# A conformer and attention layer with experts: half of the output projection in three rounded products

## Chip, cores and metric

The kernel runs on one core of a Trainium2 chip. The metric is the device time of one execution in microseconds; the kernel before takes 561.22 us (median of 3 runs, 561.11 to 561.43). Its engines are TensorE (PE in the profile, with its weight loads as PEld), VectorE (DVE), ScalarE (ACT), GpSimd (POOL) and SyncE (SP), whose queue issues nearly all DMA transfers.

## What is computed

One step of a one-layer encoder on two streams: 528 tokens of a prompt (16 learned tokens and 512 frames) and 32 tokens of a running stream, all of width 1024. Only the middle and the end matter here:

```python
h = rmsnorm(x, g_mix)
a_val, a_gate, q, k, v = jnp.split(h @ w_in, ...)
u = a_val * jax.nn.sigmoid(a_gate)
a_out = jax.nn.silu(layernorm(causal_dwconv(u_hist, conv_w, conv_b), ln_g, ln_b))   # convolution: 512 channels
b_out = head_rmsnorm(stick_breaking(q, k_all, v_all, q_start), g_sb)                # attention: 8 heads x 64
x = x + jnp.concatenate([a_out, b_out], axis=-1) @ w_out                            # output projection, 1024 x 1024
x = x + hier_moe(rmsnorm(x, g_ffn), ...)    # each token: 2 of 32 experts, weights 1024x512 and 256x1024 each
y = rmsnorm(x, g_final)
```

All of it is fp32.

## The kernel before

The tokens lie in 5 chunks of rows: four of 128 (chunks 0 to 3) and a short one of 64 (chunk 4: the last 16 prompt tokens, 16 columns that stand for nothing, 32 stream tokens). The program of each engine is written out by hand in order; the engines meet at semaphores. The stages are the input projection (to about 144 us), attention together with the last convolution taps (to about 218 us), the output projection and the choice of experts (to about 312 us), the experts (to about 525 us), and the last norm.

**Attention's end.** The last four attention steps (`NQ - NI` to `NQ - 1`) have 512 keys each. In each ACT takes the sigmoids of the scores (`shares`), copies the weights of two steps ago out of PSUM (`copy_weights`), and DVE scans and multiplies. PE turns the weights around and multiplies them with the values; `mean`, the turning of the output and then the projection follow on it.

**Output projection.** `mixt` holds the mixed rows turned around: 8 blocks `k` of 128 channels, 0 to 3 from the convolution, 4 to 7 from attention. `wout` is `w_out` in the same 8 blocks. `project(c, ks, ns)` multiplies, for chunk `c`, the blocks `ks` with halves `ns` of 512 output columns; for full chunks one fp32 product is one line of code and two matmul instructions of 512 columns. Attention's blocks of chunks 0 to 2 are done first (`LATE[0:4]`); after `turn_co` (which turns the convolution's state) come the convolution's blocks of chunks 0, 1 and 2 (`LATE[4:]`), then all of chunk 3 and of the short chunk, whose two column halves stand side by side in the array: half `n` is written to partitions 64n to 64n+63 of PSUM bank `OUT_BANK[c] + n`. Between these, PE turns the normed rows of finished chunks around (`turn_h2`) and computes the router's logits (`logits`).

**Behind it.** `residual(c)` on DVE waits for `res_done` (chunk `c` projected) and adds it to `x`; ACT sums squares, POOL takes the root, DVE scales (`normed_h2`), SP stores the rows to `h2_dram`. The choice of experts (`choose`, `place_at`, `places`, `entries` on DVE, `positions` and `table` on PE) ends in a table of rows; POOL's `gather(0)` then fetches the rows of the first two experts from `h2_dram`, and pairs of experts follow, 16 in all.

**Expert weights.** Each expert `e` has an inner matrix of 2 MB (`load_wi`) and an outer of 1 MB (`load_one_wo`), in 7 slots each; a slot is loaded again when its pair is done. Some slots lie over memory of the earlier stages: slot 0 of both kinds over columns 12288 to 18431 of `big` (`wi` slot 0 and `wo` slot 0). SP's order is written by hand. It loads 2, 3 and some outer ones, waits for `mixa_ready` (the convolution's mixed rows are in `mixt`), loads 0 and 1, stores four chunks of `h2`, loads 4 when all chunks are projected (`res_done` at 5), stores the last chunk, loads 6, and then waits for `gather(0)` to have landed (`gathered[0]`) before it loads 5 and the rest.

**Rounded tiles.** `sb_rounded` gives tiles of TensorE's rounded fp32 type over the memory of the tile that follows (`big_r` over `big`, `low_r` over `low`, `cw_r` over `cw`). The input projection already uses them: a matrix is split into a high part (a copy into the rounded type) and a low part (the difference), and one product becomes three, high x high, low x high and high x low. Each of the three is one matmul instruction.

## Time and profile before

| | |
|---|---|
| median of 3 runs | 561.22 us |
| the profiled execution, its own time | 562.51 us |
| span of its profile | 560.8 us |
| PE busy | 507.7 us, 91% of the span |
| DVE, ACT, POOL busy | 267.4, 165.8, 146.3 us |
| read from HBM | 136.29 MB |
| DMA, moved on the mean | 266 GB/s; 415 to 428 GB/s in the slices from 322 to 518 us |

The profile is of one execution. Its page gives the busy time of the engines, the span in 40 slices, the DMA queues, the chain of work that ended last, and the costliest groups of instructions by line. The trace behind it answers queries: a timeline of one engine, all instructions of a line with their shortest, median and longest duration, and the busy time of each engine in chosen windows with the clock granted to PE (1.00 is 2.4 GHz, 0.50 is 1.2 GHz) and the busy share of the 16 DMA engines. Starts are in us from the span's start. A window's columns are: window, length, then for each engine its busy us and instructions, then PE's clock, the DMA share and GB/s.

### The profile page before, as it was taken

Reading aid. Unit: us, or ns where it says so; the run is one execution under the profiler, and the core shown is the slowest. Engines: PE = TensorE matmul, PEld = TensorE weight load, DVE = VectorE, ACT = ScalarE, POOL = GpSimd, SP = SyncE. Lnnn points to the kernel's source line nnn. Section 1 sums busy time; section 2 is a strip of 40 time slices with the busy share of each in tenths; the row PEclk is TensorE's granted clock in tenths of the full one; section 3 lists DMA queues with packets and bytes.
Section 4 is the critical chain, followed back from the end, with each engine's and each line's share of the span. In section 5 each row is a group of like instructions: output and inputs, shape, how many; then the busy total and the mean of one; then the engine's idle time right before and its main releaser. Section 6 shows DMA issues by size and latency. Waiting matters only on the chain.

```text
span 560.8 us, 7885 instructions
## 1 busy us (share of the span) xinstructions
PE 507.7 (91%) x3147; PEld 320.5 (57%) x3148; DVE 267.4 (48%) x471; ACT 165.8 (30%) x280; POOL 146.3 (26%) x143
## 2 busy tenths in 40 slices
PE   5999999999979889999997999999999678798993
PEld 5679999999847567545556634344434223333330
DVE  1870788999578897225668422111111111111157
ACT  4422555554476784032112011111111110111122
POOL 3002699998210102101021202111211110111003
PEclk9999999999979999999996899999999998999997
DMA  8902855500523602599117799999999999999994
GB/s 290 246 12 61 279 158 175 195 0 1 196 76 122 226 1 49 203 429 406 58 56 302 272 415 425 421 428 419 422 421 420 425 426 424 423 418 421 393 345 164
DMA packets 44763, 148.93 MB, mean 266 GB/s; under 512 B 7124, under 2 KB 23532, under 8 KB 36279
## 3 DMA queue, kind: packets, MB, share of 16 engines
q1 hardware_dynamic: 40263, 139.63, 64.3%
q0 software_dynamic: 4464, 8.80, 4.2%
q8 instruction: 25, 0.41, 0.3%
q14 instruction: 11, 0.09, 0.1%
HBM read 136.29 MB, written 19.59 MB: 278 GB/s over the span
## 4 chain that ended last, share of the span: by engine, by line
PE 61%; DMA 20%; DVE 9%; issue 4%; SPq 4%; ACT 1%; POOL 1%; DVEq 0%; POOLq 0%; ACTq 0%
PE ps L949 18%; DMA big<-in_w_expert_out 13%; PE ps L1166 10%; PE ps L1348 9%; PE ps L1373 5%; DMA cw<-h_dram,low 4%; PE ps L914 3%; DVE ps L1928 3%; SPq L628 2%; PE ps L1069 2%; PE ps L1329 2%; DMA y_dram<-cw,low 1%; PE ps L1017 1%; DMA big<-y_dram 1%; PE ps L902 1%
## 5 line engine op out<-in xcount | busy, mean ns | idle before, releaser
L2230 DVE TENSOR_TENSOR low<-low,ps 128x256 f32<-128x256 f32 x16 | 6.7, 422 | 173.2 <-ACT low L1700 173.2
L1348 PE MATMUL ps<-big,low 128*64 128x512 f32 x320 | 85.0, 593 | 3.7 <-issue 2.3
L949 PE MATMUL ps<-cw_r 128*128 128x280 f32 x256 | 72.3, 292 | 0.0
L949 PE MATMUL ps<-low_r,cw_r 128*128 128x280 f32 x256 | 72.2, 292 | 0.0
L949 PE MATMUL ps<-cw_r,big_r 128*128 128x280 f32 x256 | 72.1, 291 | 0.0
L1851 DVE SCALAR_TENSOR_TENSOR ps<-low,cwt,ps 128x590 f32<-128x590 f32 x80 | 66.9, 837 | 2.8
L1373 PE MATMUL ps<-big,low 128*64 128x512 f32 x160 | 46.9, 629 | 11.5 <-DMA big<-in_w_expert_out 4.6
L1166 PE MATMUL ps<-cw,low 128*128 128x512 f32 x128 | 56.6, 595 | 0.0
L1348 PEld LDWEIGHTS ps<-big,low 128*64 128x64 f32 x320 | 29.8, 137 | 46.0 <-issue 45.9
L734 POOL TENSOR_TENSOR big<-big 128x590 f32<-128x590 f32 x36 | 46.9, 1304 | 3.3
L949 PEld LDWEIGHTS ps<-cw_r 128*128 128x128 f32 x256 | 47.2, 188 | 0.4 <-issue 0.4
L949 PEld LDWEIGHTS ps<-cw_r,big_r 128*128 128x128 f32 x256 | 47.3, 188 | 0.0
L949 PEld LDWEIGHTS ps<-low_r,cw_r 128*128 128x128 f32 x256 | 47.2, 188 | 0.0
L1711 ACT ACTIVATE cw<-ps,low 128x1024 f32<-128x1024 f32 x16 | 17.8, 1115 | 98.1 <-PE ps L1373 98.1
L1348 PE MATMUL ps<-low 128*64 128x512 f32 x128 | 42.3, 593 | 0.2 <-issue 0.2
L814 POOL DMA_INDIRECT y_dram<-cw,low x15 | 15.1, 1009 | 101.7 <-ACT cw L1711 96.6
L802 POOL DMA_INDIRECT cw<-h_dram,low x16 | 16.6, 1035 | 94.1 <-PE ps L1329 82.5
L1166 PEld LDWEIGHTS ps<-cw,low 128*128 128x128 f32 x128 | 23.7, 190 | 26.8 <-issue 26.8
L1700 ACT ACTIVATE low<-ps 128x256 f32<-128x256 f32 x16 | 6.2, 384 | 108.5 <-PE ps L1348 108.5
L712 POOL TENSOR_TENSOR stat<-stat,nhalf 128x1 f32<-128x1 f32 (+2 forms) x16 | 15.3, 957 | 83.9 <-DVE stat L2075 32.6
L724 POOL TENSOR_TENSOR big_r<-big,cw_r 128x1024 fp32r<-128x1024 f32 x13 | 31.2, 2400 | 11.6 <-ACT cw_r L1494 11.6
L1373 PEld LDWEIGHTS ps<-big,low 128*64 128x64 f32 x160 | 14.8, 144 | 31.3 <-issue 31.3
(274 smaller groups left out, 816.7 us busy)
## 6 DMA issues: line engine op xcount, KB each, us to landing
big<-in_w_expert_in SPq DMA_DIRECT2D x16, 2048.0 KB, 20.6
big<-in_w_expert_out SPq DMA_DIRECT2D x20, 1024.0 KB, 26.1
big<-in_w_in SPq DMA_DIRECT2D x20, 512.0 KB, 5.3
low<-in_w_expert_out SPq DMA_DIRECT2D x8, 1024.0 KB, 31.5
low<-in_w_expert_in SPq DMA_DIRECT2D x4, 2048.0 KB, 23.3
cw<-in_w_expert_in SPq DMA_DIRECT2D x4, 2048.0 KB, 27.2
low<-in_w_expert_in SPq DMA_DIRECT2D x4, 1536.0 KB, 22.5
big<-in_w_expert_in SPq DMA_DIRECT2D x6, 1024.0 KB, 32.4
```

Of the source, the lines that this page charges most:

```text
L712: pool.tensor_tensor(t, t, nhalf[0:t.shape[0], :].broadcast_to(list(t.shape)), ALU.pow).then_inc(rstd_ready, 1)
L724: pool.tensor_tensor(w_lo[j % WSLOTS], win[j % WSLOTS], w_hi[j % HSLOTS].bitcast(F32), ALU.subtract).then_inc(w_lo_ready, 1)
L734: pool.tensor_tensor(conv[:, i, :], t, conv[:, i, :], ALU.add).then_inc(pool_tap_done, 1)
L802: pool.indirect_dma_start(out=xg_of(g), out_offset=None, in_=h2_dram, in_offset=bass.IndirectOffsetOnAxis(ap=rows_of[:, g, 0:1].bitcast(U3 ...
L914: mm = pe.matmul(ps[:, 4 + c % 2, :], h[:, k, cols], wts[:, k, :], start=m == 0 and k == 0, stop=m == 2 and k == KD - 1, skip_group_check= ...
L949: return pe.matmul(ps[:, proj_bank(j) + half, 0:PROJ], w[:, k, :], h[:, k, cols], start=first, stop=last, skip_group_check=True)
L1166: mm = pe.matmul(ps[0:w, OUT_BANK[c] + n, :], mixt[:, k, P * c:P * c + w], wout[:, k, 512 * n:512 * n + 512], start=k == LATE[0], stop=k = ...
L1348: mm = pe.matmul(ps[TILE * half:TILE * half + TILE, gu_bank(g), :], xt[:, k, TILE * half:TILE * half + TILE], wi_at(2 * g + half, k), star ...
L1373: mm = pe.matmul(ps[TILE * half:TILE * half + TILE, 4 + m, :], gact_t[:, k, TILE * half:TILE * half + TILE], wo[(2 * g + half) % WO_SLOTS] ...
L1711: act.activation((yg_end if g == PAIRS - 1 else yg[b]).rearrange("p (m n) -> p m n", m=2), ps[:, 4:6, :], ACT.Copy, scale=tab[:, g, 2:3]). ...
L1851: ins = dve.scalar_tensor_tensor(acc, src, w, acc, ALU.mult, ALU.add)
L1928: dve.tensor_tensor_scan(k, k, nones[:, 0:1].broadcast_to([P, n]), carry[:, a:a + 1] if cached else 1.0, ALU.mult, ALU.max).then_inc(left_ ...
```

## The change

The convolution's half of the projection (blocks 0 to 3) is made of three rounded products; attention's half stays fp32. ACT writes the gated rows to a new place (`gated`); DVE splits them into `mixa_hi` and `mixa_lo`, block by block, and the short chunk's 64 columns into `mixa_end`, high and low side by side. ACT copies blocks 0 to 3 of `wout` into rounded high parts `wa_hi`, one in each of the last four attention steps; POOL subtracts to get the low parts `wa_lo`, between its third and fourth `head_root`. In the short chunk one matmul takes high and low of `mixa_end` together (128 columns of the array) with `wa_hi`, a second takes the high part with `wa_lo`; the result of each column half then lies in two groups of 64 partitions of one bank, and DVE adds both. `wa_hi` and `mixa_lo` lie over the slots 0 of the expert weights, so SP loads these later.

```diff
-        big_r = sb_rounded("big_r", 14336)
+        big_r = sb_rounded("big_r", 18432)
...
+        wa_hi = big_r[:, 12288:16384].rearrange("p (k n) -> p k n", k=NI)
+        wa_lo = cw_r[:, 0:4096].rearrange("p (k n) -> p k n", k=NI)
+        gated = part(19008, NI * COLS).rearrange("p (i t) -> p i t", i=NI)
+        mixa_hi = low_r[:, 0:NI * COLS].rearrange("p (k t) -> p k t", k=NI)
+        mixa_lo = big_r[:, 16384:18432].rearrange("p (k t) -> p k t", k=NI)
+        mixa_end = low_r[:, 6656:7168].rearrange("p (k h t) -> p k h t", k=NI, h=2)
...
-            sp.wait_ge(mixa_ready, NI)
-            load_wi(0)
-            load_one_wo(0)
+            sp.wait_ge(ht_lo_ready, NC + NI + 1)
+            load_wi(1)
             store_small()
-            load_wi(1)
             sp.wait_ge(small_stored, 16 * 8)
             load_one_wo(1)
             for c in range(NC):
                 if c == 4:
                     sp.wait_ge(res_done, NC)
-                    load_wi(4)
+                    load_wi(0)
                 sp.wait_ge(h2_ready, c + 1)
                 sp.dma_start(h2_dram[P * c:P * c + ROWS[c], :], h2[c % 2][0:ROWS[c], :]).then_inc(h2_stored[c % 2], 16)
+            load_wi(4)
+            load_one_wo(0)
             load_wi(6)
...
-            for g in range(len(groups)):
+            for g in range(3):
+                head_root(g)
+            for k in range(NI):
+                pool.wait_ge(w_hi_ready, WV_PARTS + 16 + k + 1)
+                pool.tensor_tensor(wa_lo[:, k, :], wout[:, k, :], wa_hi[:, k, :].bitcast(F32), ALU.subtract).then_inc(w_lo_ready, 1)
+            for g in range(3, len(groups)):
                 head_root(g)
...
                     if k < NI and c == 0:
-                        pe.wait_ge(mixa_ready, k + 1)
+                        pe.wait_ge(ht_hi_ready, NC + k + 1)
+                        pe.wait_ge(ht_lo_ready, NC + k + 1)
+                        pe.wait_ge(w_hi_ready, WV_PARTS + 16 + k + 1)
+                        pe.wait_ge(w_lo_ready, WV_PARTS + 16 + k + 1)
...
+                def factors(k):
+
+                    cols = slice(P * c, P * c + w)
+                    if k >= NI:
+                        return ((mixt[:, k, cols], wout),)
+                    return ((mixa_hi[:, k, cols], wa_hi), (mixa_lo[:, k, cols], wa_hi), (mixa_hi[:, k, cols], wa_lo))
+
                 if w < P:
-                    for k in ks:
+
+                    pe.wait_ge(ht_lo_ready, NC + NI + 1)
+                    for k in range(NI):
+                        for n in ns:
+                            half = slice(512 * n, 512 * n + 512)
+                            pe.matmul(ps[:, OUT_BANK[c] + n, :], mixa_end[:, k].rearrange("p h t -> p (h t)"), wa_hi[:, k, half],
+                                      start=k == 0, stop=False, skip_group_check=True)
+                            pe.matmul(ps[0:w, OUT_BANK[c] + n, :], mixa_end[:, k, 0, :], wa_lo[:, k, half],
+                                      start=False, stop=False, skip_group_check=True)
+                    for k in range(NI, KD):
...
-                        mm = pe.matmul(ps[0:w, OUT_BANK[c] + n, :], mixt[:, k, P * c:P * c + w],
-                                       wout[:, k, 512 * n:512 * n + 512], start=k == LATE[0], stop=k == LATE[-1],
-                                       skip_group_check=True)
+                        for m, (h, wts) in enumerate(factors(k)):
+                            mm = pe.matmul(ps[0:w, OUT_BANK[c] + n, :], h,
+                                           wts[:, k, 512 * n:512 * n + 512], start=k == LATE[0], stop=k == LATE[-1] and m == 2,
+                                           skip_group_check=True)
...
+                if q == NQ - NI:
+                    act.wait_ge(wout_loaded, 16)
+                    act.wait_ge(sums_ready, 1)
+                if NQ - NI <= q < NQ:
+                    k = q - NQ + NI
+                    act.copy(wa_hi[:, k, :], wout[:, k, :]).then_inc(w_hi_ready, 1)
...
-            act.wait_ge(ko_stored[1], 16 * 2)
-            act.wait_ge(ko_stored[2], 16 * 2)
             act.wait_ge(norm_ready, 2)
             for i in range(NI):
-                act.activation(mixt[:, i, :], yc[:, i, :], ACT.Silu, bias=vt[:, 16 + i:17 + i],
+                act.activation(gated[:, i, :], yc[:, i, :], ACT.Silu, bias=vt[:, 16 + i:17 + i],
...
             copy_co(0)
             copy_co(1)
+            dve.wait_ge(ko_stored[1], 16 * 2)
+            dve.wait_ge(ko_stored[2], 16 * 2)
+            for i in range(NI):
+                dve.wait_ge(mixa_ready, i + 1)
+                dve.tensor_copy(mixa_hi[:, i, :], gated[:, i, :]).then_inc(ht_hi_ready, 1)
+                dve.wait_ge(ht_hi_ready, NC + i + 1)
+                dve.tensor_tensor(mixa_lo[:, i, :], gated[:, i, 0:512], mixa_hi[:, i, 0:512].bitcast(F32),
+                                  ALU.subtract).then_inc(ht_lo_ready, 1)
...
-                        dve.tensor_tensor(x[0:w, c, cols], x[0:w, c, cols], ps[w * n:w * n + w, OUT_BANK[c] + n, :], ALU.add).then_inc(x2_ready, 1)
+                        link(dve.tensor_tensor(x[0:w, c, cols], x[0:w, c, cols], ps[0:w, OUT_BANK[c] + n, :], ALU.add))
+                        dve.tensor_tensor(x[0:w, c, cols], x[0:w, c, cols], ps[w:2 * w, OUT_BANK[c] + n, :], ALU.add).then_inc(x2_ready, 1)
```

`link` makes DVE wait until the instruction has ended.

How the instructions stand at three places. On ACT, the attention steps `NQ - 2` and `NQ - 1` before, from the copy of the step before them on (`ps` is PSUM; the 128x512 activations are sigmoids, and the one that waits for `onorm_ready` squares the output of an earlier group):

```order
L1607 COPY big<-ps 128x1024 [waits av_done,w_turned]
L1625 ACTIVATE big<-ps 128x512 [waits onorm_ready,av_done]
L1597 ACTIVATE big<-ps 128x512 [waits w_turned,z_ready]
L1598 ACTIVATE ps<-ps 128x512
L1597 ACTIVATE big<-ps 128x512
L1598 ACTIVATE ps<-ps 128x512
L1607 COPY big<-ps 128x1024 [waits av_done,w_turned] x3
```

and the same place in the change (`cw` is where `wout` lies):

```order
L1638 COPY big<-ps 128x1024 [waits av_done,w_turned]
L1678 CAST big_r<-cw 128x1024
L1656 ACTIVATE big<-ps 128x512 [waits onorm_ready,av_done]
L1628 ACTIVATE big<-ps 128x512 [waits w_turned,z_ready]
L1629 ACTIVATE ps<-ps 128x512
L1628 ACTIVATE big<-ps 128x512
L1629 ACTIVATE ps<-ps 128x512
L1638 COPY big<-ps 128x1024 [waits av_done,w_turned]
L1678 CAST big_r<-cw 128x1024
L1638 COPY big<-ps 128x1024 [waits av_done,w_turned] x2
```

A cast stands ahead of the last sigmoids and another between the last three copies.

On DVE, before, from the layer norm's product (`L1914`) over the copies of the turned state (`L1997`) to the first `residual`:

```order
L1914 TENSOR_TENSOR big<-ps,big 128x4x512 [waits devsq_ready,spread_done]
L1914 TENSOR_TENSOR big<-ps,big 128x4x64
L1997 COPY big<-ps 30x512 [waits co_turned] x2
L2051 TENSOR_TENSOR x<-x,ps 128x1024 [waits res_done,router_loaded]
L2137 TENSOR_SCALAR low<-low 128x5 [waits zero_ready]
```

and in the change:

```order
L2032 COPY big<-ps 30x512 [waits co_turned] x2
L2077 CAST low_r<-big 128x576 [waits mixa_ready,ko_stored2,ko_stored1]
L2079 TENSOR_TENSOR big_r<-big,low_r 128x512 [waits ht_hi_ready]
L2077 CAST low_r<-big 128x576 [waits mixa_ready]
L2079 TENSOR_TENSOR big_r<-big,low_r 128x512 [waits ht_hi_ready]
...
L2081 CAST low_r<-big 128x4x64
L2083 TENSOR_TENSOR low_r<-big,low_r 128x4x64 [waits ht_hi_ready]
L2098 TENSOR_TENSOR x<-x,ps 128x1024 [waits res_done,router_loaded]
```

The ten instructions of the split stand behind the copies of the state, which wait for PE.

On SP, before, from the wait for the convolution's rows to the wait for the first gather (`128x4096` is an inner matrix, `128x2048` an outer one; slot 0 is the first):

```order
L576 DMA big<-in_w_expert_in 128x4096 [waits mixa_ready]
L581 DMA big<-in_w_expert_out 128x2048
L565 DMA out_4<-big 30x512 [waits co_ready]
L566 DMA out_7<-big 30x512
L576 DMA big<-in_w_expert_in 128x4096
L581 DMA big<-in_w_expert_out 128x2048 [waits small_stored]
L605 DMA h2_dram<-low 128x1024 [waits h2_ready] x4
L576 DMA low<-in_w_expert_in 128x4096 [waits res_done]
L605 DMA h2_dram<-low 64x1024 [waits h2_ready]
L576 DMA cw<-in_w_expert_in 128x4096
L574 DMA low<-in_w_expert_in 128x3072 [waits gsub_ready,h2_stored1,gathered0,h2_stored0,logit_done]
```

and in the change:

```order
L582 DMA big<-in_w_expert_in 128x4096 [waits ht_lo_ready]
L571 DMA out_4<-big 30x512 [waits co_ready]
L572 DMA out_7<-big 30x512
L587 DMA big<-in_w_expert_out 128x2048 [waits small_stored]
L609 DMA h2_dram<-low 128x1024 [waits h2_ready] x4
L582 DMA big<-in_w_expert_in 128x4096 [waits res_done]
L609 DMA h2_dram<-low 64x1024 [waits h2_ready]
L582 DMA low<-in_w_expert_in 128x4096
L587 DMA big<-in_w_expert_out 128x2048
L582 DMA cw<-in_w_expert_in 128x4096
L580 DMA low<-in_w_expert_in 128x3072 [waits gsub_ready,h2_stored1,gathered0,h2_stored0,logit_done]
```

One inner and one outer matrix have moved from ahead of the stores to between `res_done` and the wait for the first gather.

## Rows read from the trace of the kernel before

**Rows 1.** The page's first part: busy us, share of the span, instructions.
```profile
PE 507.7 (91%) x3147; PEld 320.5 (57%) x3148; DVE 267.4 (48%) x471; ACT 165.8 (30%) x280; POOL 146.3 (26%) x143
```

**Rows 2.** A window inside the expert stage; columns as told above.
```profile
350.00:400.00 50.00, 46.98 (x232) 20.12 (x230) 7.40 (x13) 5.99 (x8) 7.59 (x9) 1.00 1.01 422
```

**Rows 3.** Timeline of SP's queue: start us, us, queue, line, transfer.
```profile
292.58 0.34 SPq L576 DMA_DIRECT2D low<-in_w_expert_in  x1
297.85 0.52 SPq L605 DMA_DIRECT2D h_dram<-low  x1
298.41 0.59 SPq L576 DMA_DIRECT2D cw<-in_w_expert_in  x1
311.88 0.80 SPq L574 DMA_DIRECT2D low<-in_w_expert_in  x2
```

**Rows 4.** Windows of 1 us between the last projection and the first gather.
```profile
294.00:295.00 1.00, 1.00 (x10) 0.87 (x8) 0.88 (x1) 1.00 (x4) 0.41 (x1) 1.00 0.60 147
...
307.00:308.00 1.00, 1.00 (x11) 0.86 (x8) 0.71 (x5) 0.98 (x4) 0.00 (x0) 0.50 0.00 0
...
310.00:311.00 1.00, 1.00 (x7) 1.00 (x6) 0.47 (x4) 0.00 (x0) 0.94 (x1) 0.50 0.66 168
311.00:312.00 1.00, 1.00 (x6) 1.00 (x6) 0.00 (x0) 0.00 (x0) 0.00 (x0) 0.50 0.47 95
```

**Rows 5.** Chain of work that ended last: start us, us, engine, line, instructions.
```profile
24.22 5.54 PE ps L914 x24
...
243.08 13.73 PE ps L1166 x32
...
285.52 7.04 PE ps L1157 x32
```

**Rows 6.** ACT's cast of a weight block by line; timeline of ACT and PE, attention's end.
```profile
L1494 ACT CAST cw_r<-big x16: 1037/1052/1066, 22.0 to 126.5; 128x1024 fp32r<-128x1024 f32 x16
...
199.05 0.60 ACT L1597 ACTIVATE big<-ps 128x512 f32<-128x512 f32 x1 [0.61 <-PE ps L1020]
...
203.37 0.60 ACT L1597 ACTIVATE big<-ps 128x512 f32<-128x512 f32 x1 [1.50 <-PE ps L1020]
...
207.09 0.60 ACT L1597 ACTIVATE big<-ps 128x512 f32<-128x512 f32 x1 [0.20 <-PE ps L1020]
...
210.27 1.06 PE L1054 MATMUL ps<-ident,big 128*128 128x128 f32 x8 [0.60 <-ACT big L1607]
```

**Rows 7.** POOL: the subtraction of a weight block by line; the fourth head root.
```profile
L724 POOL TENSOR_TENSOR big_r<-big,cw_r x13: 2382/2399/2421, 53.2 to 130.2; 128x1024 fp32r<-128x1024 f32 x13
...
214.38 0.24 POOL L760 TENSOR_SCALAR stat_h<-stat_h 128x8 f32<-128x8 f32 x1 [17.62 <-DVE stat_h L1968]
```

**Rows 8.** DVE: the state's copies; cast and subtraction of 1024 columns by line.
```profile
242.68 1.27 DVE L1997 COPY big<-ps 30x512 f32<-30x512 f32 x2 [4.74 <-PE ps L1139]
...
L1783 DVE CAST cw_r<-low x4: 678/694/696, 19.8 to 33.0; 128x1024 fp32r<-128x1024 f32 x4
...
L1795 DVE TENSOR_TENSOR low_r<-low,cw_r x4: 1218/1226/1228, 22.7 to 33.7; 128x1024 fp32r<-128x1024 f32 x4
```

**Rows 9.** Timeline: the first and the last chunk's residual on DVE, the first gather on POOL.
```profile
250.06 1.22 DVE L2051 TENSOR_TENSOR x<-x,ps 128x1024 f32<-128x1024 f32 x1 [6.10 <-PE ps L1166]
...
292.58 1.40 DVE L2056 TENSOR_TENSOR x<-x,ps 64x512 f32<-64x512 f32 x2 [0.71 <-PE ps L1157]
...
308.29 1.30 POOL L802 DMA_INDIRECT cw<-h_dram,low  x1 [11.32 <-DVE low L2177]
```

**Rows 10.** All 16 gathers of the expert stage, from issue to landing.
```profile
DMA to landing us min/median/max: 3.4/10.0/11.3
```

**Rows 11.** Windows of PE alone in the attention stage: busy us, PE's clock, DMA share.
```profile
160.00:162.00 2.00, 0.95 (x20) 0.99 0.02 4
162.00:164.00 2.00, 1.18 (x16) 0.50 0.00 0
...
168.00:170.00 2.00, 2.00 (x22) 0.80 0.03 8
```

More of the change, by code:

```diff
@@ L1149, in ready @@
                     if k < NI and c == 0:
-                        pe.wait_ge(mixa_ready, k + 1)
+                        pe.wait_ge(ht_hi_ready, NC + k + 1)
+                        pe.wait_ge(ht_lo_ready, NC + k + 1)
+                        pe.wait_ge(w_hi_ready, WV_PARTS + 16 + k + 1)
+                        pe.wait_ge(w_lo_ready, WV_PARTS + 16 + k + 1)
                     elif k == NI:
                         pe.wait_ge(mixb_ready, mixed(c))
-                if w < P:
-                    for k in ks:
+                def factors(k):
[3 more added lines that the diff above has]
+                    return ((mixa_hi[:, k, cols], wa_hi), (mixa_lo[:, k, cols], wa_hi), (mixa_hi[:, k, cols], wa_lo))
+                if w < P:
+                    pe.wait_ge(ht_lo_ready, NC + NI + 1)
[7 more added lines that the diff above has]
+                    for k in range(NI, KD):
                         for n in ns:
                             mm = pe.matmul(ps[w * n:w * n + w, OUT_BANK[c] + n, :], mixt[:, k, P * c:P * c + w],
-                                           wout[:, k, 512 * n:512 * n + 512], start=k == LATE[0], stop=k == LATE[-1],
+                                           wout[:, k, 512 * n:512 * n + 512], start=False, stop=k == KD - 1,
                                            skip_group_check=True)
@@ L1165, in project @@
                             ready(k)
-                        mm = pe.matmul(ps[0:w, OUT_BANK[c] + n, :], mixt[:, k, P * c:P * c + w],
-                                       wout[:, k, 512 * n:512 * n + 512], start=k == LATE[0], stop=k == LATE[-1],
-                                       skip_group_check=True)
+                        for m, (h, wts) in enumerate(factors(k)):
+                            mm = pe.matmul(ps[0:w, OUT_BANK[c] + n, :], h,
+                                           wts[:, k, 512 * n:512 * n + 512], start=k == LATE[0], stop=k == LATE[-1] and m == 2,
+                                           skip_group_check=True)
                 if ks[-1] == LATE[-1] and ns[-1] == 1:
@@ L2037, in _ @@
             copy_co(1)
+            dve.wait_ge(ko_stored[1], 16 * 2)
[6 more added lines that the diff above has]
+                                  ALU.subtract).then_inc(ht_lo_ready, 1)
+            dve.tensor_copy(mixa_end[:, :, 0, :], gated[:, :, 512:COLS]).then_inc(ht_hi_ready, 1)
+            dve.wait_ge(ht_hi_ready, NC + NI + 1)
+            dve.tensor_tensor(mixa_end[:, :, 1, :], gated[:, :, 512:COLS], mixa_end[:, :, 0, :].bitcast(F32),
+                              ALU.subtract).then_inc(ht_lo_ready, 1)
             def wide(t, n):
```

## The prediction

> **What bounds the kernel now.** I read the page's busy times first: PE is busy 91% of the span [rows 1], so shorter matmuls look like time. The windows say that this holds only up to the experts: inside the expert stage the 16 DMA engines are busy throughout and move 422 GB/s [rows 2]; there the weights are the limit, and PE's work is cover. What an earlier stage is worth is therefore what it does to the moment from which that stream runs without a gap. SP's queue shows the moment: the load at 311.88 is the one that waits for the first gather to have landed [rows 3]. Ahead of it the DMA engines stood still (share 0.00 at 307) until the gather's own data from 310 on [rows 4]. So the end follows the landing of `gather(0)`: it moves with it one for one, unless the stream has gaps later, and the windows show none. The chain of waits up to there runs through PE's projection [rows 5], then over DVE and POOL to the gather at 308.29 [rows 9]. I follow that chain through the change.
>
> **ACT's four casts.** A weight block of 128x1024 took 1.05 us to cast [rows 6]. The first two fall into ACT's waits of 0.61 and 1.50 us for PE's scores [rows 6]. The third stands ahead of the last sigmoids, where ACT waited only 0.20: 1.05 less 0.20 and some 0.15 of overlap between instructions makes them 0.7 late. DVE has the step before still to scan, but the copy behind these sigmoids is late too, and at 210.27 PE waits for just that copy (0.60 idle, released by ACT) [rows 6]; from there PE is busy without a gap into the projection. The fourth cast stands before a copy that waits for PE anyway. Bounds: 0 (PE would have waited otherwise) to 1.1 (one whole cast). I take **+0.7**, the row nearest to it being ACT's own short wait.
>
> **POOL's four subtractions.** 2.40 us each [rows 7], each behind its cast; the last cast ends about 211.8, so the last subtraction ends about 214.3, when the fourth head root started (214.38) [rows 7]. Nothing is added; if ACT were a microsecond later still, that root, and PE's turning of the output behind it, would be late by as much.
>
> **Fewer matmul cycles.** An fp32 product of 512 columns cost 13.73 us / 16 = 0.858 us (32 instructions, two for a product) [rows 5]. The rounded matmul of the same shape in the input projection cost 5.54 / 24 = 0.231 us [rows 5], weight loads hidden; three cost 0.693. That is 0.165 less in each of 4 chunks x 4 blocks x 2 halves = 32 products: **-5.3**. In the short chunk, 7.04 us for all [rows 5], attention's half stays 3.52; the convolution's becomes 16 matmuls that cannot stand side by side, 16 x 0.231 = 3.7 instead of 3.52: **+0.2**.
>
> **The wait for the split.** DVE splits behind the copies of the state, which ended at 242.68 + 1.27 = 243.95 [rows 8]. A block takes a cast of 576 columns, 0.694 x 576/1024 = 0.39, and a subtraction of 512, 1.226 / 2 = 0.61 [rows 8], with the handover 1.03; the four are ready at 245.0, 246.0, 247.0 and 248.1. PE started these blocks at 243.08 [rows 5]. Now its first column half ends 0.7 after the fourth block, at 248.8, the second 2.8 later at 251.6; before, it was 243.08 + 6.87 = 249.95. So chunk 0 ends 1.65 later although its own products are 1.3 shorter: the wait costs 3.0. Its residual, at 250.06 [rows 9], moves by the same 1.65, and PE, only 0.3 late after chunk 1, waits some 0.3 more for the rows of chunk 0: **+3.3** together. The later chunks keep their gain, for DVE's work there starts when PE has projected. The wait is in the program order; its bounds (2.5 to 3.8) come from the handovers alone.
>
> **The short chunk's second add.** Two adds of 64x512 took 1.40 us [rows 9]; now there are four, one after the other, and the squares, the root and the last rows' store all wait: **+1.4**, with nothing beside it, since ACT turns to its next copies only behind these squares.
>
> Up to the issue of `gather(0)` that is 0.7 - 5.3 + 0.2 + 3.3 + 1.4 = **+0.3**. What the projection gains is given back before the table is made.
>
> **Slots 0, loaded later.** The end of the projection, R, was 285.52 + 7.04 = 292.56 [rows 5] and moves by -1.1 (all terms but the adds). The last rows' store came 5.3 after R (297.85) [rows 3] and now comes 6.7 after. Behind it stood one matrix of 2 MB; now 2 + 1 + 2 MB, with the store 5.5 MB, 13.05 us at 422 GB/s [rows 2], after some 1.6 us of start (the load issued at 292.58 moved only 147 GB/s at 294) [rows 3, 4]. So the queue empties at R + 21.4. The gather is issued at R + 15.7 + 1.4 = R + 17.2; its data began 1.7 after its issue and it landed 3.6 after [rows 3, 4, 9]. At R + 18.9 it thus meets 2.5 us of weights. In the expert stage, under full load, a gather took 10.0 us (median; 3.4 the shortest) [rows 10]: 1.13 us of DMA time (0.66 + 0.47) [rows 4] spread over some 7.6, a share of one seventh. So 0.35 of it is moved during the 2.5 us and 0.8 behind them: landing at R + 22.8 instead of R + 20.8, **+2.0**. Bounds: 0 (the weights are through) to 3 (the queue drains at 385 GB/s). I take 2.0, since the loaded gathers are the nearest rows.
>
> The Trainium skill, "DMA: Bandwidth & Descriptors", section "Queues, rings and completion order", says that each DMA engine goes round robin between its queue rows, a packet at a time. By that the gather would have every other turn and land about 1.1 late, not 2.0, and the sum would be 562.6. The 10.0 us of this trace speak against equal turns.
>
> The sum against the profiled execution: 562.51 + 0.3 + 2.0 = 564.8. The runs shown have their median at 561.22, 1.29 lower, so the forecast is 561.22 + 2.3 = **563.5 us**. A measurement of this kernel can tell about 0.2%, 1.1 us, from no change.
>
> **Rivals.** (B) *The gather isn't held up.* If the weights are through before it, or it passes between them in turns, the last term is 0 to 1.1: 561.5 to 562.6, mostly not slower. It decides at R + 19: is the queue still full? For it: the margin is only 2.5 us. Against: 5.5 MB behind the store need 13 us at the best rate of the trace. (C) *PE's clock falls during the split.* At 162 us the granted clock went from 1.00 to 0.50 after PE had been busy 0.95 of 2 us, and it was back only in the window at 168 [rows 11]. During the split PE is idle for two microseconds and then busy 0.7 of each 1.03. If the clock falls there, some 2.5 to 6.5 us of projection run at half speed: 1.2 to 3.2 more, 564.7 to 566.7. For it: PE is idle there about as much as ahead of 162. Against: those were short matmuls, these are full ones. (D) *The clock holds while the experts are chosen.* At 307 PE ran at 0.50 [rows 4]; if the moved work keeps it at 1.00, up to 2 us of table and logits go, and with a gather that isn't held up the time is 559.5 to 561.0. Against: the adds leave PE idle for longer, not shorter.
>
> **How the numbers follow.** Forecast, 562.6 to 564.5: 0.45 (0.04 of it within 0.2%). B: 0.27 (0.22 within, 0.05 slower). C: 0.18, slower. D: 0.10 (0.06 faster, 0.04 within). So faster 0.06, same 0.30, slower 0.64. The range runs from a little under B's low end, 561.0 (the gain and the casts may each be off by 0.3), to C's upper end, 566.6; it leaves out D and little else.
>
> **What the profile of the changed kernel would show.** Casts of 1.05 us on ACT between the sigmoids, and the projection starting 0.7 later; three matmuls of 0.231 us for a product; PE idle about 2 us after it has turned the state, then waiting at each of three more blocks; the first residual near 252.4; the last chunk's near 291.5, four adds of 0.7; `gather(0)` issued near 308.6 with the DMA share at 1 when its data start, and the load behind it near 314.2. If that load is at 312.3 or earlier, the term of the slots is wrong; if the first residual is not late, the wait is; if the granted clock shows 0.50 between 245 and 260, C holds. And if the end doesn't move with that load, my reading that the experts are bound by their weights is wrong.

## The result and the profile after

The changed kernel takes 571.29 us (median; its runs lie between 569.71 and 575.03), the kernel before, run beside it, 561.33 (561.11 to 561.55). The ratio is 1.019 [1.014, 1.024]: about 10 us slower, where 563.5 was forecast with a range up to 566.6. The direction was right, the size far off. The profiled execution took 570.66 us (span 568.9; before 562.51 and 560.8).

The two moments on which the prediction rests, on SP's queue (start, length, engine, line; L582 `load_wi`, L587 `load_one_wo`, L609 the store of h2):

```profile
293.85 0.34 SPq L582 DMA_DIRECT2D big<-in_w_expert_in  x1
300.56 0.51 SPq L609 DMA_DIRECT2D h_dram<-low  x1
...
302.41 0.45 SPq L582 DMA_DIRECT2D cw<-in_w_expert_in  x1
318.17 0.80 SPq L580 DMA_DIRECT2D low<-in_w_expert_in  x2
```

R, the end of the projection, shows as the load of `wi(0)` at 293.85, against 292.58 in [rows 3]: +1.3, where -1.1 was forecast. The first gather has landed at 318.17, against 311.88: +6.3, where +2.3 was forecast. The last matrix that SP's queue holds ahead of that landing is `wi(6)`, issued at 302.41. The DMA view of 285 to 330 tells how long it and the gathers took from issue to landing (the last number), ahead of that the packets and MB of SP's queue (q1) and of POOL's (q0):

```profile
q1 hardware_dynamic: 1306, 11.89, 69.0%
q0 software_dynamic: 432, 0.66, 3.9%
...
cw<-in_w_expert_in SPq DMA_DIRECT2D x1, 2048.0 KB, 15.2
...
cw<-h_dram,low POOLq DMA_INDIRECT x3, 6.3
```

So `wi(6)` landed at 317.6, and the gather half a microsecond behind it. On PE (L1197 `project`, L1263 `logits`, L1360 `turn`, L1379 `gate_up`):

```profile
219.59 7.03 PE L1197 MATMUL ps<-cw,low 128*128 128x512 f32 x16
...
245.97 0.47 PE L1197 MATMUL ps<-big_r,low_r 128*128 128x512 f32 x1 [2.07 <-DVE low_r L2077]
...
248.73 0.63 PE L1197 MATMUL ps<-big_r 128*128 128x512 f32 x1
249.16 0.63 PE L1197 MATMUL ps<-cw_r,low_r 128*128 128x512 f32 x1
...
274.00 0.80 PE L1197 MATMUL ps<-big_r,low_r 128*128 128x512 f32 x1
...
298.49 3.25 PE L1263 MATMUL ps<-low 128*128 128x36 f32 x16 [2.15 <-ACT low L1696]
...
318.13 1.10 PE L1360 MATMUL ps<-ident,cw 128*128 128x128 f32 x8 [1.90 <-DMA cw<-h_dram,low]
...
321.41 9.44 PE L1379 MATMUL ps<-big,low 128*64 128x512 f32 x32
```

The wait for the split is there (2.07 us), and behind it matmuls start 0.43 us apart (248.73, 249.16) rather than 0.23. The first pair of experts takes 9.44 us; in the kernel before it took 7.09. The kernel before, where the projection begins and at its first pair:

```profile
218.77 7.03 PE L1166 MATMUL ps<-cw,low 128*128 128x512 f32 x16
...
314.88 7.09 PE L1348 MATMUL ps<-big,low 128*64 128x512 f32 x32
```

The windows of the changed kernel show PE's clock in both places, and the DMA engines (columns: window, length, busy us and instructions of PE, PEld, DVE, ACT, POOL, then clock, DMA share, GB/s):

```profile
247.00:248.00 1.00, 0.93 (x3) 0.48 (x3) 0.96 (x3) 0.00 (x0) 0.00 (x0) 0.84 1.05 442
248.00:251.00 3.00, 3.00 (x8) 2.24 (x8) 1.76 (x5) 0.00 (x0) 0.00 (x0) 0.50 0.94 330
...
316.00:317.00 1.00, 0.23 (x2) 0.04 (x1) 0.00 (x0) 0.00 (x0) 0.00 (x0) 1.00 0.71 259
317.00:318.00 1.00, 0.00 (x0) 0.00 (x0) 0.00 (x0) 0.00 (x0) 0.00 (x0) 1.00 0.11 41
318.00:319.00 1.00, 0.87 (x8) 0.86 (x8) 0.00 (x0) 0.00 (x0) 0.00 (x0) 1.00 0.00 0
319.00:320.00 1.00, 1.00 (x22) 0.85 (x20) 0.74 (x1) 0.00 (x0) 0.00 (x1) 0.68 0.99 197
...
331.00:332.00 1.00, 1.00 (x10) 0.83 (x8) 0.42 (x1) 0.28 (x1) 0.00 (x0) 1.00 0.67 180
```

Two things to see. The DMA engines ran nearly dry at 317, and `wi(6)` and the gather landed within the next 1.2 us. And at 331, behind the slow first pair, the stream of weights ran partly dry again (180 GB/s), since the next loads wait for that pair's slots. The end of the span moved by 8.1, more than the landing.

DVE has the first residual at 254.04 ([rows 9]: 250.06) and the short chunk's four adds of 0.7 us, and POOL issues `gather(0)` at 311.77 ([rows 9]: 308.29); POOL's fourth head root is not held up by the subtractions ([rows 7]):

```profile
254.04 1.22 DVE L2098 TENSOR_TENSOR x<-x,ps 128x1024 f32<-128x1024 f32 x1 [4.21 <-PE ps L1197]
...
293.86 0.68 DVE L2103 TENSOR_TENSOR x<-x,ps 64x512 f32<-64x512 f32 x1 [0.74 <-PE ps L1187]
...
296.00 0.69 DVE L2104 TENSOR_TENSOR x<-x,ps 64x512 f32<-64x512 f32 x1
```

```profile
214.58 0.24 POOL L766 TENSOR_SCALAR stat_h<-stat_h 128x8 f32<-128x8 f32 x1 [0.27 <-DVE stat_h L2003]
...
311.77 1.30 POOL L813 DMA_INDIRECT cw<-h_dram,low  x1 [12.09 <-DVE low L2225]
```

### The profile page after: what moved, and what is told of

Its sections match the earlier page's. It is cut to its first block, busy times and chain, and to the rows that moved or that the text cites. A ratio compares the mean times of both kernels' runs of the same rounds, so it can differ in the third digit from the quotient of the medians.

```text
span 568.9 us, 7979 instructions
## 1 busy us (share of the span) xinstructions
PE 508.9 (89%) x3179; PEld 330.8 (58%) x3180; DVE 274.8 (48%) x483; ACT 169.4 (30%) x284; POOL 156.3 (27%) x147
## 4 chain that ended last, share of the span: by engine, by line
PE 60%; DMA 22%; DVE 7%; SPq 4%; issue 3%; ACT 2%; POOL 1%; DVEq 0%; POOLq 0%; ACTq 0%
PE ps L960 17%; DMA big<-in_w_expert_out 12%; PE ps L1379 9%; PE ps L1197 8%; DMA cw<-h_dram,low 5%; PE ps L1404 5%; PE ps L925 3%; SPq L634 2%; DMA big<-y_dram 2%; PE ps L1080 2%; PE ps L1360 2%; DVE ps L1963 2%; PE ps L1263 1%; DMA y_dram<-cw,low 1%; PE ps L1065 1%
## 5 line engine op out<-in xcount | busy, mean ns | idle before, releaser
L1379 PE MATMUL ps<-big,low 128*64 128x512 f32 x320 | 87.4, 610 | 5.2 <-issue 3.9
L1379 PEld LDWEIGHTS ps<-big,low 128*64 128x64 f32 x320 | 29.9, 141 | 49.6 <-issue 49.6
L1379 PE MATMUL ps<-low 128*64 128x512 f32 x128 | 42.3, 593 | 0.5 <-issue 0.5
L718 POOL TENSOR_TENSOR stat<-stat,nhalf 128x1 f32<-128x1 f32 (+2 forms) x16 | 15.7, 986 | 82.7 <-DVE stat L2123 28.5
L1963 DVE TENSOR_TENSOR_SCAN ps<-ps,negs 128x128 f32<-128x128 f32 (+4 forms) x36 | 26.2, 752 | 11.8 <-ACT ps L1624 10.0
L1379 PE MATMUL ps<-cw,low 128*64 128x512 f32 x64 | 28.2, 593 | 1.3 <-issue 1.3
## 6 DMA issues: line engine op xcount, KB each, us to landing
low<-in_w_expert_in SPq DMA_DIRECT2D x4, 2048.0 KB, 21.4
```

Of the source, the lines that this page charges most:

```text
L718: pool.tensor_tensor(t, t, nhalf[0:t.shape[0], :].broadcast_to(list(t.shape)), ALU.pow).then_inc(rstd_ready, 1)
L1379: mm = pe.matmul(ps[TILE * half:TILE * half + TILE, gu_bank(g), :], xt[:, k, TILE * half:TILE * half + TILE], wi_at(2 * g + half, k), star ...
L1963: dve.tensor_tensor_scan(k, k, nones[:, 0:1].broadcast_to([P, n]), carry[:, a:a + 1] if cached else 1.0, ALU.mult, ALU.max).then_inc(left_ ...
```

## Experiments

All times are medians; the kernel before, run beside each group, had 562.0 (e1 to e8, e9 to e11) and 561.6 (e12).

| run | us | ratio to before |
|---|---|---|
| e1: before, SP's new order alone | 567.66 | 1.010 [1.008, 1.012] |
| e2: new, split ahead of the state's copies | 567.56 | 1.012 [1.009, 1.015] |
| e3: new, chunk 3's copy ahead of the squares | 570.57 | 1.015 [1.013, 1.017] |
| e4: new, more filling matmuls | 568.78 | 1.014 [1.011, 1.017] |
| e5: new, `wi(6)` behind the gather's issue | 573.86 | 1.023 [1.018, 1.029] |
| e6: before, no filling matmuls ahead of the experts | 564.20 | 1.004 [1.003, 1.006] |
| e7: new, mends and all loads behind the gather's issue | 571.81 | 1.016 [1.012, 1.020] |
| e8: e1 with 28 filling matmuls | 565.65 | 1.006 [1.005, 1.008] |
| e9: new, casts earlier | 569.61 | 1.014 [1.012, 1.015] |
| e10: new, mended, SP's order kept | 563.03 | 1.002 [1.001, 1.004] |
| e11: e10 without the gap in SP's queue | 560.10 | 0.996 [0.995, 0.998] |
| e12: before with e11's fillers and swap | 563.23 | 1.003 [1.002, 1.004] |

**e1: the loads alone.**

```diff
-            load_wi(0)
-            load_one_wo(0)
-            store_small()
             load_wi(1)
+            store_small()
...
-                    load_wi(4)
+                    load_wi(0)
...
+            load_wi(4)
+            load_one_wo(0)
             load_wi(6)
```

> The kernel before with one change: SP's order of the new kernel (wi(1) alone behind the mixed rows; wi(0) where wi(4) was; wi(4) and wo(0) behind the last store of h2, ahead of wi(6)). All arithmetic is as before. Theory (the loss has three parts: the wait for the split, low clock, late slots): the gather lands 2 to 3 us later, nothing ahead of R changes, so 563.5 to 566.5, the upper end if the first pair of experts then runs at clock 0.50 as in the new kernel. Rival 1 (the late slots alone are the cause): about 570. Rival 2 (the slots cost nothing, because in the new kernel the table, not the queue, sets the gather): 561 to 562.

567.66, at the upper end and a little over: 5.6 us lost with not one instruction of the arithmetic changed. SP, then PE (L1329 `turn`, L1348 `gate_up`), then the windows around the landing:

```profile
292.32 0.34 SPq L576 DMA_DIRECT2D big<-in_w_expert_in  x1
...
316.40 0.80 SPq L574 DMA_DIRECT2D low<-in_w_expert_in  x2
```

```profile
316.36 1.97 PE L1329 MATMUL ps<-ident,cw 128*128 128x128 f32 x8 [3.71 <-DMA cw<-h_dram,low]
...
320.65 8.33 PE L1348 MATMUL ps<-big,low 128*64 128x512 f32 x32
```

```profile
313.00:314.00 1.00, 0.00 (x0) 0.00 (x0) 0.00 (x0) 0.00 (x0) 0.00 (x0) 1.00 0.83 312
314.00:315.00 1.00, 0.00 (x0) 0.00 (x0) 0.00 (x0) 0.00 (x0) 0.00 (x0) 1.00 0.24 90
315.00:316.00 1.00, 0.00 (x0) 0.00 (x0) 0.00 (x0) 0.00 (x0) 0.00 (x0) 1.00 0.05 16
```

The gather was issued at 308.03, 15.7 after R, yet landed at 316.4, 8.3 us later and 2 us after the DMA share had gone. The last matrix, `wi(6)`, had landed only 0.3 us before it (316.1). PE then ran its turn and the first part of the first pair, up to 323, at 0.50. Landing minus the load at R is 24.1 here; in the new kernel 24.3, in e2 24.4, in e3 24.6, in e4 24.5, in e8 24.2, in e9 24.4, in e10 24.7, although these gathers were issued between 15.7 and 18.2 us after R. In the kernel before it was 19.3. In all of those with the new order the gather landed 0.1 to 0.6 us behind `wi(6)`. So with the new order SP's queue sets the landing, and the choice of experts, with the second add in it, has slack.

**e2: the split's place.**

```diff
-            copy_co(0)
-            copy_co(1)
             dve.wait_ge(ko_stored[1], 16 * 2)
...
                               ALU.subtract).then_inc(ht_lo_ready, 1)
+            copy_co(0)
+            copy_co(1)
```

> The new kernel with DVE's split of the gated rows moved ahead of its two copies of the state. Theory: the blocks are ready at about 240.8, 241.9, 243.0 and 244.1, when PE comes to them at 243.9; PE's idle 2 us and the clock of 0.50 at 248 to 251 go, the first residual moves from 254.0 to about 249.6, R from 293.8 to 289.5 to 291 (PE then waits some 1.4 us for the first rows), and the whole run gains 3 to 4.5 us: 567 to 568.5. Rival (the time is set behind R, by the logits at the low clock and the first pair): R moves by as much, but the end by under 1.5 us: 570 to 571.

567.56, 3.7 less than the new kernel, as the theory had it (the executions lay between 565.5 and 570.4, so the 3.7 is rough). PE goes from its transposes straight into the rounded matmuls:

```profile
242.58 1.04 PE L1150 MATMUL ps<-ident,low 128*30 128x128 f32 x8
243.37 0.48 PE L1197 MATMUL ps<-big_r,low_r 128*128 128x512 f32 x1
```

R comes at 288.93, 4.9 earlier. The clock at the split was 1.00 in the profiles of all four kernels with the split ahead (e2, e7, e10, e11), and 0.50 for some 3.4 us in four of the five with it behind (the new kernel, e4, e5, e9; not e3).

**e3: the logits of chunk 3.**

```diff
-            sumsq_x2(4)
             copy_h2t(3)
+            sumsq_x2(4)
```

> The new kernel with one swap on ACT: the copy of chunk 3's turned rows (copy_h2t(3)) ahead of the squares of the short chunk. PE's logits of chunk 3 then start at about 296, not 298.5, at clock 1.00, so they end at 298 rather than 301.8. Theory (the second add hurts by holding up that copy and so the clock): the table is ready 1.3 to 3.5 us earlier, the gather is issued at 308.3 to 310.5; but SP's queue is full until about 317, so it lands at most 1.5 us earlier, and the first pair still runs at 0.50: 569.5 to 570.5. Rival (the chain of the choice sets the end one for one): 567.5 to 568.5.

570.57, at the upper edge of what was expected: the logits ran at full clock right away, but the end hardly moved, because the queue sets the landing. The profiled execution, the slowest of four (574.16), showed something else. PE's wait of 1.23 us for ACT at 210, which the casts have doubled ([rows 6]: 0.60), was here followed by the low clock:

```profile
211.00:212.00 1.00, 1.00 (x6) 1.00 (x7) 0.97 (x3) 0.69 (x1) 0.23 (x1) 0.54 0.00 0
212.00:217.00 5.00, 5.00 (x23) 4.71 (x22) 2.26 (x3) 1.01 (x1) 4.04 (x3) 0.50 0.00 0
```

The projection began 3.1 us later than in the profile of the new kernel. That happened in two of the six profiles with these casts (e3, e7).

**e4: the clock from R on.**

```diff
-WARM = 12
+WARM = 28
...
-            busy(6)
+            busy(14)
...
+            busy(3)
             logits(4)
...
+            busy(6)
             positions(4)
```

> The new kernel with more filling matmuls on PE (busy): 14 for 6 ahead of the logits of chunk 3, 3 ahead of those of chunk 4, 6 ahead of positions(4), and 28 for 12 while the gather is awaited. Theory (low clock is a cause of its own): the granted clock stays at 1.00 from 293 to the first pair, which takes 7.1 rather than 9.4 us; the stream of weights no longer runs dry at 331 to 333; the gather is issued near 309 but still meets the full queue: 566.5 to 568.5. Rival 1 (only the wait for the queue counts): 570 to 571.5, whatever the clock. Rival 2 (the fillers themselves hold up the logits): over 571.

568.78, 0.3 over what was expected; the executions lay between 566.0 and 571.1, so the size is not sharp. In the profile the first pair took 7.09 us, and the stream had no gap at 330 to 333. There the gather landed 5.5 later than before, but the span was only 3.4 longer.

**e5: an order for the gather.**

```diff
+            pool.sem_inc(issued, 1)
             gather(1)
...
+            sp.wait_ge(issued, 1)
             load_wi(6)
```

> The new kernel with one change of SP's order: the load of wi(6) is issued only when POOL has issued gather(0). In the new kernel and in e1 to e4 the gather landed 24.1 to 24.6 us after the load issued at R, whether it was issued 15.7 or 17.9 us after R, 1.2 to 2.3 us after the DMA share had gone. Theory (a gather lands only when all that was queued before it is through): with 2 MB fewer ahead of it the queue is empty at R + 18.5, so the gather, issued at R + 18, lands at about R + 21.5, the load behind it is issued near 315.4 instead of 318.2, and the end gains 1 to 3 us (wi(6) has still to be moved): 568 to 570.5. Rival (weights and gather share the engines in turns, and what is queued behind the gather takes from it as well): landing still at R + 23.5 or later, 571 or more.

573.86, slower than the new kernel. The edit did not give the order that it was made for: SP's load went out at 310.51, 0.2 ahead of the row of POOL's gather at 310.72, so the theory was not tested. The gather landed behind that load:

```profile
310.51 0.33 SPq L583 DMA_DIRECT2D cw<-in_w_expert_in  x1
319.17 0.80 SPq L581 DMA_DIRECT2D low<-in_w_expert_in  x2
```

```profile
310.72 1.30 POOL L815 DMA_INDIRECT cw<-h_dram,low  x1 [11.32 <-DVE low L2228]
```

The queue was nearly empty then (share 0.40 in the window at 310), and still the gather needed 8.4 us: the 2 MB issued 0.2 us ahead of it landed 8.4 us after their issue too, at 318.9. The rival's numbers came (landing 25.6 after R, over 571), but not by its condition, since the load was not behind the gather.

**e6: the clock of the first pair by itself.** In the kernel before, `WARM = 12` became `WARM = 0`.

> The kernel before without the 12 filling matmuls that PE does while it awaits the first gather; nothing else. PE is then idle for some 4.5 us ahead of the first pair. Theory (the clock of the first pair is a cause of its own): the gather lands at the same time, but the first pair runs at clock 0.50 for most of its length, 9 to 9.5 us instead of 7.1, the stream of weights gets a gap near 325, and the end moves by 2 to 4 us: 563.5 to 565.5. Rival (the experts are bound by their weights, so a slow first pair is hidden): 561 to 562.

564.20, as expected. The gather landed 0.4 later; the first pair ran at half clock up to 321, some 5 of its 9.7 us, and the stream got its gap:

```profile
316.50 9.68 PE L1348 MATMUL ps<-big,low 128*64 128x512 f32 x32
```

```profile
325.00:326.00 1.00, 1.00 (x6) 0.14 (x2) 0.00 (x0) 0.00 (x0) 0.00 (x0) 1.00 0.23 90
326.00:327.00 1.00, 1.00 (x10) 0.85 (x8) 0.36 (x1) 0.38 (x1) 0.00 (x0) 1.00 0.06 25
```

**e7: everything together, wrongly.** The edits of e2, e3 and e5, with fillers as in e10 (18 ahead of the experts), and further:

```diff
-            sp.wait_ge(gathered[0], 16)
             load_wi(5)
```

> The new kernel with all suspected causes taken away together: split ahead of the copies of the state; the copy of chunk 3's turned rows ahead of the squares of the short chunk; filling matmuls after the logits of chunk 3 (9), ahead of those of chunk 4 (3), of positions(4) (6), and 18 for 12 while the gather is awaited; wi(6), wi(5) and wo(4) issued right behind the gather's issue, no longer behind its landing. Theory (nothing else is wrong with the change): R at about 289, gather issued at R + 15.5, landed at R + 20, no gap in the stream of weights from R on; 7 MB instead of 4 to move behind R but 4 us of idle DMA fewer than in the kernel before: 556.5 to 560. Rival (the change costs something that was not found): 562 or more.

571.81, far over the 556.5 to 560 expected. With 5 MB issued at 309.0 to 310.4, beside the gather (309.25), the landing came at 319.57, 10.3 us after the issue. That is the 10.0 us of [rows 10], and it was in the middle of the queue, which lasted to 325: 2.4 us behind `wi(6)`, issued 0.2 us ahead of the gather, and 2 to 7 us ahead of the loads issued 0.3 us and more behind it. So here the loads behind the gather seem to have delayed it as well; the wait of SP for the landing, which I had taken away, keeps them out. The clock also fell at 211, as in e3.

**e8: e1 with the clock held.** `WARM = 28` in e1.

> The kernel of e1 (the kernel before with the new order of SP alone, 567.7) with 28 filling matmuls for 12 while the gather is awaited. Theory (of the 5.6 us that e1 lost, some 2 are the late landing and 3 to 4 the first pair at clock 0.50 and the gap that it leaves in the stream): gather lands as in e1, R + 24; first pair in 7.1 us; 563.5 to 565. Rival (the landing alone counts): 566.5 to 568.

565.65, 0.65 over the expected band, 2.0 less than e1. The first pair took 7.09 us, the gap was gone, the landing was as late as in e1 (316.74). So of the 5.6 us of e1 some 3.7 are the late landing, and 2.0 the low clock that follows on it.

**e9: the casts.**

```diff
-                if NQ - NI <= q < NQ:
-                    k = q - NQ + NI
+                if q in CASTS:
+                    k = CASTS.index(q)
...
+            CASTS = (NQ - 5, NQ - 4, NQ - 3, NQ - 1)
```

> The new kernel with ACT's four casts one after the steps NQ-5, NQ-4, NQ-3 and NQ-1 instead of NQ-4 to NQ-1, so that none stands ahead of the last sigmoids. In two of the six profiles of kernels with the casts (e3 and e7) PE's clock was at 0.50 from 211.5 to 217.5, behind its wait of 1.23 us for ACT at 210, and the projection began at 222.7 instead of 219.6. Theory (that wait, 0.60 in the kernel before, lets the clock fall in some executions and makes most of the spread of the new kernel, 569.7 to 575): the wait is back at about 0.6, the projection begins at 218.8 to 219.0, the clock is 1.00 there in every profile; 569 to 570.5, no run over 572. Rival (the spread comes from the split and from the stages behind it): same median less 0.7, runs to 574 as before.

569.61, with all four executions between 569.35 and 570.58: the spread of 5 us shrank to 1.2. That the casts made the spread is not shown by this alone: e10, with the same casts, spreads over 4.0 us in ten executions. PE's wait is back at its old length:

```profile
210.42 1.06 PE L1065 MATMUL ps<-ident,big 128*128 128x128 f32 x8 [0.59 <-ACT big L1638]
```

**e10 and e11: mended, and the queue's gap closed.** e10 joins e2, e3 and e9 with fillers:

```diff
             logits(3)
+            busy(9)
             turn_h2(4)
+            busy(3)
             logits(4)
...
+            busy(6)
             positions(4)
...
-WARM = 12
+WARM = 28
```

> The new kernel with the order of SP as it is there, and the rest mended: casts as in e9; split ahead of the copies of the state; the copy of chunk 3's turned rows ahead of the squares of the short chunk; filling matmuls (9 after the logits of chunk 3, 3 ahead of those of chunk 4, 6 ahead of positions(4), 28 for 12 while the gather is awaited). Theory: R at about 288.2, 4.4 ahead of the kernel before; the gather lands 24.4 after R, at 312.6, against 311.9; the first pair takes 7.1 us: 560 to 562.5, no difference to the kernel before. Rival (something else of the change costs time): over 564.

563.03, half a microsecond over the band. In its profile R came at 288.0, the gather landed 24.7 later, and the fillers had ended 2.1 us before that; the clock was at 0.50 from 313 to 319, and the first pair took 8.5 us. e11 adds:

```diff
                     load_wi(0)
+                    load_wi(4)
...
-            load_wi(4)
             load_one_wo(0)
             load_wi(6)
...
-WARM = 28
+WARM = 20
```

> e10 with wi(4) loaded right behind wi(0) when all chunks are projected, so ahead of the last store of h2, and wo(0), wi(6) behind that store as before; 20 filling matmuls while the gather is awaited. Nothing is loaded less; the queue merely has no gap of 1.5 to 2 us while SP waits for the last rows. Theory (the queue's end sets the landing): the queue is empty at about R + 19 instead of R + 22.5, the gather, issued at R + 17, lands at R + 20.6 to 21.5, at about 309 to 310, 2 to 3 us ahead of the kernel before: 557.5 to 560. Rival (the last store now comes through later and holds up the gather's issue): as e10 or slower.

560.10, 0.36% faster than the kernel before, with nothing loaded less:

```profile
288.39 0.34 SPq L582 DMA_DIRECT2D big<-in_w_expert_in  x1
...
310.99 0.80 SPq L580 DMA_DIRECT2D low<-in_w_expert_in  x2
```

```profile
310.95 1.09 PE L1363 MATMUL ps<-ident,cw 128*128 128x128 f32 x8 [1.79 <-DMA cw<-h_dram,low]
...
313.45 7.09 PE L1382 MATMUL ps<-big,low 128*64 128x512 f32 x32
```

R is 4.2 earlier than in [rows 3], the landing 0.9 earlier. The landing came 22.6 after R, not 20.6 to 21.5: again only when the share had gone (0.61 in the window at 309, 0.06 at 310), 0.3 behind `wi(6)` (310.6).

**e12: do the mends alone do it?** The kernel before with the swap of e3 and the fillers (4, 3, 6 and 20).

> The kernel before with those of e11's mends that it can take, and nothing of the change: the copy of chunk 3's turned rows ahead of the squares of the short chunk, and filling matmuls (4 after the logits of chunk 3, 3 ahead of those of chunk 4, 6 ahead of positions(4), 20 for 12 while the gather is awaited). It tells whether e11's gain belongs to the change or to the fillers. Theory (e11 gains by R, 4 us earlier, of which the 3 MB loaded late take back most): the clock stays at 1.00 through the choice for most of the time, the gather is issued at 306.5 to 308 instead of 308.3, and lands as much earlier; 560.3 to 561.5, so that e11's 560.1 is not, or hardly, better. Rival (the fillers do nothing here, for the chain runs over DVE): 561.5 to 562.5.

563.23: even slower than before, with the clock at 1.00 throughout. The gather was issued at 308.88, 0.6 later than in [rows 9], of which R (292.86) is 0.3, so a faster PE does not shorten the choice of experts, whose chain runs over DVE. So the fillers and the swap don't make e11's gain; what is left for it is the projection, with R 4.2 earlier. SP's order of e11 was not tried in the kernel before. Why e12 is 1.6 us slower was not settled; its profiled execution (562.33) is no slower than that of the kernel before (562.51), so the trace does not show it.

## Why the prediction was wrong, by its steps

Of the profiled execution's error of 5.9 us (570.7 for 564.8), 2.4 lie in R, 1.5 between R and the landing, and 2.0 behind the landing. These are the three steps that failed: the split's wait was priced for a full clock, the end of the queue came too early in the sum, and the end was to follow the landing one for one.

**Right.** The casts: the projection began 0.8 late (0.7 forecast). POOL's subtractions: 2.36 us each, nothing added. The second add: 1.4 us of its own. It had something beside it, though: the gather was issued 17.9 after R, not 17.2, and in e3, where ACT copies chunk 3's rows ahead of the squares that wait for the adds, 17.1. So the issue moved by 3.5, not 0.3; behind the full queue this cost little.

**Fewer matmul cycles: nearly.** Rounded matmuls cost 0.233, where 0.231 was forecast. With the split ahead (e11: projection begun at 218.58, `wi(0)` loaded at 288.39; PE waits only 0.5 for the rows of chunk 0) R came 4.0 earlier against the projection's start than before, not 5.1. Twice a rounded product follows an fp32 one directly, and that first matmul lasts 0.80 (the row at 274.00) rather than 0.39: 0.4 each. The short chunk took 7.48 rather than 7.24.

**The wait for the split: rival C was part of the result.** It was priced for a clock of 1.00. The wait itself came as worked out (2.07 us, blocks 1.10 apart), but PE then ran some 3.4 us at 0.50, about 1.6 us more, and the first residual came at 254.04 rather than 252.4. With the switches and the short chunk that is about what R is late, 293.85 instead of 291.5. C had 0.18, and its reason against (full matmuls) was not enough. The same happened in two places that no rival named: at 211, where the casts doubled a wait, in some executions; and at the first pair.

**Slots 0: the term was mis-sized.** It was +2.0, with bounds of 0 to 3. In e1, where it stands without the second add, the landing came 24.1 after R instead of 19.3, +4.8. In the new kernel it came 6.3 late: 1.3 from R and 5.0 behind R (24.3 against 19.3; forecast 22.8). What failed is the end of the queue. The store came 6.7 after R and hardly anything moved up to 302, as forecast; but then SP's queue moved 5.44 MB from 302 to 317, 363 GB/s and not 422. The 422 GB/s of [rows 2] are those of all queues; in the same window SP's queue alone moved 19.23 MB, 385 GB/s, which the prediction had only in a bound. So the DMA share fell near 317, 23 after R, where 21.4 was forecast.

What the gather adds behind that was forecast nearly right (1.4; measured some 1.3). An estimate with the prediction's figures (data 1.7 after the issue, 1.13 us of DMA time, a seventh of the bandwidth while the queue is full, 0.8 to the landing) and the measured end of the queue (the last quarter of a microsecond with a share of 0.4 or more) comes within 0.4 us of the landing in eight of the ten runs that have late slots and keep SP's wait, but is 0.8 and 1.4 us too early in e1 and e8. Why those two are later was not settled.

The Trainium skill, "DMA: Bandwidth & Descriptors", section "Queues, rings and completion order", has each engine go round robin between its queues, a packet at a time; the prediction read this as every other turn of equal length and the gather 1.1 late. The turns are not equal here: by the rows of 285 to 330 a packet of SP's queue held 9.1 KB on the mean, one of POOL's 1.5 KB. If the packets that the profile counts are these turns, the gather's part is by that estimate again about a seventh, and the rule is no rival to [rows 10]. What the runs speak against is equal shares: in e5 the gather took 8.4 us beside 2 MB and 3.5 in the kernel before, where equal shares would add some 1.1.

**"The end moves one for one with the landing": wrong in both directions.** With the clock held, e8's landing is 4.9 later and its time 3.7 longer. In the profiles in which the clock fell while PE waited for the gather, the first pair took 8.3 to 9.9 us, and the next loads, which wait for its slots, came too late: 2.0 us more (e1 less e8), 2.2 in e6 without any late load. I had written that the stream has no gap later, because the windows before showed none; they were taken with a first pair at full clock.

Each by itself: late landing 3.7 (e8), first pair's clock 2.0 (e1 less e8), split 3.7 (new less e2), casts 1.7 (new less e9). That is 11.1 for a loss of 9.3 to 10; the rest is the shorter projection or overlap between the four, which was not separated. The last two rest on four executions on each side, and those of the new kernel spread over 5 us: the 3.7 is barely clear of that, the 1.7 is not. Not tried: a place for the high and low parts outside slots 0.

## What to carry to other kernels

Price a wait that you add on TensorE twice: for its length, and for the matmuls behind it at half clock, and look whether something else waits for those. In these runs a small transfer that others depend on landed behind the large one issued before it, even by 0.2 us, so keep it alone, and ask of each byte that you move later what it will stand in front of. Price the drain of a queue at the rate of that queue, not of all queues together. A shorter stage is worth something only when what it feeds can start earlier: e11 got its gain when the queue behind the stage was put in order too.

## What the runs showed of the hardware

A VectorE product of 128x512 with a strided operand took 1.09 us before and 1.25 us (median; up to 1.34) in the changed kernel; the slow ones lie beside rounded matmuls, those beside fp32 ones took 1.09 to 1.10 (270.74 and 271.96). That the matmuls are the cause was not tested. Shortest, median and longest in ns, before and after:

```profile
L2068 DVE TENSOR_TENSOR low<-x,low x10: 1070/1088/1095, 252.1 to 295.5; 128x512 f32<-128x512 f32 x8, 64x512 f32<-64x512 f32 x2
```

```profile
L2116 DVE TENSOR_TENSOR low<-x,low x10: 1075/1253/1341, 256.1 to 298.2; 128x512 f32<-128x512 f32 x8, 64x512 f32<-64x512 f32 x2
```

A rounded matmul with 64 stationary columns is no cheaper than one with 128: in the short chunk of the changed kernel they take turns and start 0.23 us apart (286.58 with 64, 286.81 with 128, 287.05 with 64). And an equal wait did not always have an equal effect: 1.23 us at 210 was followed by clock 0.50 in two of six profiles, and the projection began 3.1 us later there.
